# Packing sixteen experts' rows into twelve tiles, with f32 column tiles instead of split weights

## The edit

Each expert now owns 96 row slots, and sixteen times 96 slots make twelve tiles of 128, so that a tile holds rows of two experts. Gate/up and down use plain f32; each product is done per expert on a column tile of 32 or 64 columns of the stationary operand (tiles of kinds 0, 1 and 2 in turn have three, two and three of them). The splits of weights and rows are gone, and half of the turned rows is copied by ScalarE and half by VectorE. Six experts' weights are resident instead of four. The activation, its transpose and the output rows have one buffer where they had two. Rows past 96 of an expert go to spare tiles of 128, up to eleven, one at a time.

```diff
-TILES = 24
-SPARE = 8
-SPARE_SLOTS = (0, 3)
-SLOT = [0, 1, 2, 3] * 3 + [1, 2, 0, 3]
-NEXT = {8: 14, 9: 12, 10: 13, 11: 15}
-WS = 4
+CAP = 96
+NT = NE * CAP // P
+SPARE = 11
+TILES = NT + SPARE
+TAIL = NT - 2
+WS = 6
+SLOT = [0, 1, 2, 4, 3, 5, 0, 1, 2, 4, 3, 5, 1, 0, 2, 3]
+PIECES = [[(0, 0, 96, 0), (1, 96, 32, 0)], [(1, 0, 64, 32), (2, 64, 64, 0)], [(2, 0, 32, 64), (3, 32, 96, 0)]]
+COL_TILES = [[(0, 0, 64), (0, 64, 32), (1, 96, 32)], [(1, 0, 64), (2, 64, 64)], [(2, 0, 32), (3, 32, 32), (3, 64, 64)]]
...
-                load_gate_up(l, 2, 2)
-                load_down(l, 2, 2)
+                for e in (2, 3):
+                    load_gate_up(l, e, SLOT[e])
+                    load_down(l, e, SLOT[e])
                 sp.wait_ge(fn_x[0], at(fn_x, l, NTILE))
                 sp.wait_ge(spill[0], at(spill, l, 16 + 16 * NTILE))
                 for s in range(2):
                     sp.wait_ge(xg_in[s][0], at(xg_in[s], l, 16))
                 stand(sp)
-                load_gate_up(l, 3, 3)
-                load_down(l, 3, 3)
...
+                for e in (4, 5):
+                    load_gate_up(l, e, SLOT[e])
+                    load_down(l, e, SLOT[e])
+
+                for j in range(NT - 2):
+                    sp.wait_ge(gu_mm[0], at(gu_mm, l, j + 1))
+                    stand(sp)
+                    for e in range(AT_HAND, NE):
+                        if freed_by(e) == j:
+                            load_gate_up(l, e, SLOT[e])
...
-                def gate_up(n, s, i, between=None):
-
-                    pe.wait_ge(gu_dn[0], at(gu_dn, l, n * 2 + 1))
+                def gate_up(n, s, tiles):
+
+                    pe.wait_ge(xg_up[0], at(xg_up, l, n + 1))
                     pe.wait_ge(xg_dn[0], at(xg_dn, l, n + 1))
...
                     for k in range(DC):
...
-                        up, low = gu_high[s][k // 4][:, k % 4, :, :], gu_low[i][:, :, k, :]
-                        mm(bank(2 + s), xg_hi[s][:, k, :], up, start=(k == 0), stop=False)
-                        mm(bank(2 + s), xg_lo[s][:, k, :], up, start=False, stop=False)
-                        ins = mm(bank(2 + s), xg_hi[s][:, k, :], low, start=False, stop=(k == DC - 1))
+                        for i, lo, w in tiles:
+                            ins = mm(ps[lo:lo + w, 2 + s, :], xT[s][:, k, lo:lo + w], gu_w[i][:, :, k, :],
+                                     start=(k == 0), stop=(k == DC - 1), skip_group_check=True)
                     ins.then_inc(gu_mm[0], 1)
...
                     for a in range(2):
                         for k in range(2):
-                            ins = mm(bank(4 + 2 * s + a), ehT[s][:, P * k:P * k + P], down_w[i][:, k, 512 * a:512 * a + 512],
-                                     start=(k == 0), stop=(k == 1))
+                            for i, lo, w in tiles:
+                                ins = mm(ps[lo:lo + w, 4 + 2 * s + a, :], ehT[:, P * k + lo:P * k + lo + w], down_w[i][:, k, 512 * a:512 * a + 512],
+                                         start=(k == 0), stop=(k == 1), skip_group_check=True)
                     ins.then_inc(dn_mm[0], 1)
...
-                weights_high(0, 0, 0, 0, (0, 1))
...
-                        weights_low(e + 2, e % 2, SLOT[e + 2], (0, 1))
```

More of the change, by code:

```diff
@@ L81 @@
 END_BANKS = [0, 2, 4, 6, 0]
-DVE_LINKS = 62
+DVE_LINKS = 60
 NMIX = 12
@@ L114, in by_vector, with last_tile, use, freed_by @@
     return MIX_DVE.index((i, name)) + 1
+def last_tile(e):
+    return 3 * (e // 4) + (0, 1, 2, 2)[e % 4]
+def use(e):
+    return SLOT[:e].count(SLOT[e])
+def freed_by(e):
+    return last_tile(max(x for x in range(e) if SLOT[x] == SLOT[e]))
 def unit_no(i, name):
@@ L203, in hybrid_streaming_encoder @@
             "x_keep": [P, 4096],
[L204 to L209, removed]
+            "ew5": [P, 6144],
+            "xg_a": [P, 1024],
+            "acts": [P, 512],
+            "ew4": [P, 6144],
             "yo_a": [P, 1024],
@@ L316, in hybrid_streaming_encoder @@
         xres = [moe["x_keep"][:, D * t:D * t + D] for t in range(4)] + [moe["x_last"][:, :]]
-        xrow = [moe["rows_tok"][:, D * t:D * t + D] for t in range(4)] + [moe["yo_a"][:, :]]
+        xrow = [moe["ew5"][:, D * t:D * t + D] for t in range(4)] + [moe["yo_a"][:, :]]
         gain_mix = ksv[:, :, :].rearrange("p t n -> p (t n)")[:, 512:512 + D]
@@ L325, in hybrid_streaming_encoder @@
                    [moe_r["ew3"][:, 512 * k:512 * k + 512] for k in range(DC)]]
[L327 to L332, removed]
@@ L333, in hybrid_streaming_encoder @@
-        yo = [moe["yo_a"][:, :], moe["yo_b"][:, :]]
+        xg = [moe["xg_a"][:, :], moe["yo_b"][:, :]]
+        xT = [moe["xT"][:, D * i:D * i + D].rearrange("p (k n) -> p k n", k=DC) for i in range(2)]
+        hh = moe["acts"][:, 0:DE]
+        hp = pool_out_all[:, 0:DE]
+        ehT = pool_out_all[:, DE:DE + 2 * P]
+        yo, yo_spare = moe["yo_a"][:, :], moe["xT"][:, D:2 * D]
         gu_w = [moe[f"ew{i}"][:, 0:4096].rearrange("p (m k n) -> p m k n", m=2, k=DC) for i in range(WS)]
-        gu_low = [moe_r[f"ew{i}"][:, 0:4096].rearrange("p (m k n) -> p m k n", m=2, k=DC) for i in range(WS)]
@@ L342, in hybrid_streaming_encoder @@
-        share = {(w, t): moe["ew2"][:, P * i:P * i + P] for i, (w, t) in enumerate(((0, 2), (1, 2), (0, 3)))}
+        g1 = [moe["ew5"][:, D * t:D * t + D] for t in range(4)] + [moe["ew1"][:, 1296:2320]]
+        g2 = [moe["ew4"][:, D * t:D * t + D] for t in range(4)] + [moe["xT"][:, 0:D]]
+        share = {(w, t): moe["ew5"][:, 4096 + 2 * T + P * i:4096 + 2 * T + P * i + P] for i, (w, t) in enumerate(((0, 2), (1, 2), (0, 3)))}
         place = moe_r["ew0"][:, 1296:1296 + 2 * T].rearrange("p (i n) -> p i n", i=2)
-        y_high = [moe_r["yo_a"][:, :], moe_r["yo_b"][:, :]]
@@ L345, in hybrid_streaming_encoder @@
-        y_low = [moe_r["gu_hi_b"][:, D * i:D * i + D] for i in range(2)]
-        kept = [ap.bitcast(F32) for ap in (moe_r["gu_hi_b"][:, :], moe_r["yo_a"][:, :], moe_r["yo_b"][:, :], moe_r["ew0"][:, 1296:1296 + 2 * T])]
+        y_high = [moe_r["yo_b"][:, :], moe_r["yo_a"][:, :]]
+        y_low = [moe_r["ew4"][:, 4096 + D * i:4096 + D * i + D] for i in range(2)]
         ident = con[:, K_ID:K_ID + P]
@@ L368, in hybrid_streaming_encoder @@
         xres_d = dram("xres_d", [P, 4 * D])
-        kept_d = [dram(f"kept_d{i}", [P, n]) for i, n in enumerate((2 * D, D, D, 2 * T))]
         valid = con[:, K_VALID:K_VALID + 20].rearrange("p (t j) -> p t j", t=NTILE)
-        step128 = con[:, K_STEP:K_STEP + 5]
+        steps = con[:, K_STEP:K_STEP + 5]
         tile_no = con[:, K_TILE:K_TILE + SPARE]
-        e128 = con[:, K_E128:K_E128 + NE]
+        e_rows = con[:, K_E128:K_E128 + NE]
         iota = con[:, K_IOTA:K_IOTA + P]
@@ L525, in hybrid_streaming_encoder @@
         xsp_in = [sem(f"xsp_in{l}") for l in range(DEPTH)]
-        uses = [NE // WS + (SPARE // 2 if i in SPARE_SLOTS else 0) for i in range(WS)]
+        uses = [SLOT.count(i) + (SPARE if i == SPARE_SLOT else 0) for i in range(WS)]
         gu_in = [sem(f"gu_in{i}", 32 * uses[i]) for i in range(WS)]
         dn_in = [sem(f"dn_in{i}", 16 * uses[i]) for i in range(WS)]
-        xg_in = [sem(f"xg_in{s}", 16 * NE // 2) for s in range(2)]
+        xg_in = [sem(f"xg_in{s}", 16 * NT // 2) for s in range(2)]
         xg_tr = sem("xg_tr", TILES)
@@ L542, in hybrid_streaming_encoder @@
         yo_ev = sem("yo_ev", TILES - 2)
-        ys_wr = [sem(f"ys_wr{s}", 16 * (TILES // 2 - 1), start=16) for s in range(2)]
+        ys_wr = sem("ys_wr", 16 * (TILES - 2))
         gath = [sem(f"gath{t}", 32) for t in range(NTILE)]
@@ L787, in _ @@
                 stand(sp)
-                load_gate_up(l, 3, 3)
-                load_down(l, 3, 3)
-                for e in range(NE):
-                    if e + WS < NE:
-                        sp.wait_ge(gu_mm[0], at(gu_mm, l, e + 1))
-                        stand(sp)
[L795 to L799, removed]
+                for e in (4, 5):
[7 more added lines that the diff above has]
+                            load_gate_up(l, e, SLOT[e])
+                    if j:
+                        sp.wait_ge(dn_mm[0], at(dn_mm, l, j))
+                        stand(sp)
+                        for e in range(AT_HAND, NE):
+                            if freed_by(e) == j - 1:
+                                load_down(l, e, SLOT[e])
                 if l + 1 < DEPTH:
-                    sp.wait_ge(dn_mm[0], at(dn_mm, l, NE - 3))
+                    sp.wait_ge(dn_mm[0], at(dn_mm, l, NT - 2))
                     stand(sp)
@@ L804, in _ @@
                     first_cols(l + 1, 0)
-                    sp.wait_ge(dn_mm[0], at(dn_mm, l, NE - 2))
+                    small_loads(l + 1)
+                    sp.wait_ge(gu_mm[0], at(gu_mm, l, NT))
                     stand(sp)
[L807 to L812, removed]
-                    stand(sp)
[L814 to L818, removed]
-                        n = spare(it)
[L820 to L830, removed]
```

(221 more changed lines are left out.)

206 lines of the change are left out of this document (117 added, 89 removed).

## The program it belongs to

```python
def hier_moe(xn, p):
    lg = xn @ p["w_router_group"] + p["b_router_group"]          # 4 groups, top 1
    ...
    top_v, top_i = lax.top_k(le_g, TOP_K)                        # 2 of the group's 4 experts
    w_top = jax.nn.softmax(top_v, axis=-1) * p_grp
    ...
    for e in range(N_EXPERTS):                                   # 16
        h = jax.nn.silu(xn @ p["w_exp_gate"][e]) * (xn @ p["w_exp_up"][e])   # 1024 -> 256
        out = out + combine[..., e:e + 1] * (h @ p["w_exp_down"][e])         # 256 -> 1024
    return out
```

## Where the time went without the edit

| | before |
|---|---|
| median of three, us | 1352.38 |
| profiled execution, span, us | 1347.4 |
| TensorE matmul busy | 1277.2 us, 95% |
| TensorE weight load busy | 1033.6 us, 77% |
| VectorE busy | 905.2 us, 67% |
| ScalarE busy | 721.6 us, 54% |
| moved by DMA | 228.47 MB, mean 170 GB/s |
| weights of experts | 32 each of gate, up and down, 1024 KB each |

### Its profile

The page is one execution under the profiler, slowest core; times in us unless marked ns, Lnnn a source line. Parts: engine busy times, 40 slices in busy tenths (PEclk is TensorE's granted clock), DMA queues, the critical chain, the costliest instruction groups (busy, mean ns, idle before and its releaser), DMA issues.

```text
span 1347.4 us, 20192 instructions
## 1 busy us (share of the span) xinstructions
PE 1277.2 (95%) x7634; PEld 1033.6 (77%) x7634; DVE 905.2 (67%) x1372; ACT 721.6 (54%) x1168; POOL 251.8 (19%) x196
## 2 busy tenths in 40 slices
PE   7989988999999999999889999999999999999998
PEld 6787755999998767677577877569999977577764
DVE  5656856866666277887575476668666653878875
ACT  6337865755444355665442387566554534556551
POOL 0310040334330010100333000403433200200003
PEclk9999999999999999999989999999999999999999
DMA  8243030232325379998813100303232163899956
GB/s 274 71 140 105 1 125 1 70 96 87 102 88 234 145 285 404 413 412 291 279 63 104 47 3 1 126 1 87 79 121 92 63 255 124 342 398 417 408 213 215
DMA packets 93305, 228.47 MB, mean 170 GB/s; under 512 B 16459, under 2 KB 60517, under 8 KB 80230
## 3 DMA queue, kind: packets, MB, share of 16 engines
q1 hardware_dynamic: 81126, 179.42, 36.6%
q0 software_dynamic: 7904, 32.64, 6.7%
q10 hardware_dynamic: 4176, 15.09, 2.8%
HBM read 198.57 MB, written 33.79 MB: 172 GB/s over the span
## 4 chain that ended last, share of the span: by engine, by line
PE 43%; DVE 3%; ACT 3%; issue 1%; DMA 1%; ACTq 0%; PEldq 0%; DVEq 0%; POOLq 0%
PE ps L1581 4%; PE ps L1366 3%; PE ps L1365 3%; PE ps L1367 3%; PE ps L1557 2%; PE ps L1559 2%; PE ps L1558 2%; PE ps L998 2%; PE ps L1000 2%; PE ps L999 2%; PE ps L1343 1%; PE ps L1419 1%; PE ps L1199 1%; PE ps L1421 1%; PE ps L1420 1%
## 5 line engine op out<-in xcount | busy, mean ns | idle before, releaser
L2313 DVE TENSOR_TENSOR wr_r<-wr,work_r 128x512 fp32r<-128x512 f32 (+4 forms) x134 | 97.0, 751 | 25.1 <-ACT work_r L1686 22.3
L897 POOL DMA_INDIRECT rows_back<-xrow_d,row_of x32 | 34.6, 1082 | 421.9 <-PE ps L1542 220.0
L1365 PE MATMUL ps<-big_r,work_r 128*128 128x272 f32 x384 | 111.1, 289 | 0.0
L1367 PE MATMUL ps<-big_r,wr_r 128*128 128x272 f32 x384 | 110.9, 289 | 0.0
L1559 PE MATMUL ps<-ew_r,rows_tok_r 128*128 128x512 f32 x256 | 99.9, 390 | 0.0
L2313 DVE TENSOR_TENSOR ew_r<-ew,gu_hi_a_r 128x2048 fp32r<-128x2048 f32 x32 | 73.0, 2287 | 17.3 <-ACT gu_hi_a_r L2119 17.3
L865 POOL TENSOR_TENSOR gate_m<-wr 128x512 f32<-128x512 f32 x24 | 33.4, 1393 | 250.7 <-PE ps L1367 250.2
L999 PE MATMUL ps<-x_ybr_r,work_r 128*128 128x272 f32 x256 | 74.5, 291 | 0.0
L1886 ACT ACTIVATE work<-ps 128x272 f32<-128x272 f32 x72 | 28.5, 396 | 85.0 <-PE ps L1367 84.9
L1365 PEld LDWEIGHTS ps<-big_r,work_r 128*128 128x128 f32 x384 | 73.1, 190 | 0.0
L1367 PEld LDWEIGHTS ps<-big_r,wr_r 128*128 128x128 f32 x384 | 72.6, 189 | 0.0
(11 more groups left out here) (455 smaller groups left out, 3960.7 us busy)
## 6 DMA issues: line engine op xcount, KB each, us to landing
wr<-in_w_in SPq DMA_DIRECT2D x64, 512.0 KB, 4.8
ew<-in_w_exp_gate SPq DMA_DIRECT2D x32, 1024.0 KB, 6.7
ew<-in_w_exp_up SPq DMA_DIRECT2D x32, 1024.0 KB, 10.3
ew<-in_w_exp_down SPq DMA_DIRECT2D x32, 1024.0 KB, 9.7
wr<-in_w_out SPq DMA_DIRECT2D x16, 512.0 KB, 4.6
rows_d<-yo_a ACTq DMA_DIRECT2D x14, 512.0 KB, 8.1
rows_d<-yo_b ACTq DMA_DIRECT2D x14, 512.0 KB, 8.4
rows_d<-in_zeros POOLq DMA_DIRECT2D x10, 512.0 KB, 9.4
```

What stands on the lines that cost most here:

```text
L897: pool.indirect_dma_start(xg[:, e % 2, :], None, xrow_d, bass.IndirectOffsetOnAxis(ap=row_of[:, e:e + 1], axis=0)).then_inc(xg_in[e % 2][0 ...
L1365: mm(bank(b, HALF), hi, x_hi, start=(k == 0 and name in ("A11", "A12", "S1")), stop=False, skip_group_check=True)
L1367: ins = mm(bank(b, HALF), lo, x_hi, start=False, stop=(k == 3), skip_group_check=True)
L2313: return v_.tensor_tensor(o_, a, b, op)
```

## On the chip

Change in run time: +12.3%.

The kernel with the change takes 1517.95 us (median of four, 1515.46 to 1520.71); before it took 1351.74 us in the same comparison. The ratio is 1.1227, 95% interval 1.1207 to 1.1247: 12% slower, 166 us. The forecast was 1304 us.

A forecast was written before the change was run, and what follows sets the result against it. TensorE was taken to bound both layers' expert loops: 12 tiles of 11.7 us, 141 us, replace 165 us a layer, saving 24 each, 48 in all; with some 3 us taken back it gave 1304 us, range 1285 to 1332.

The forecast's parts named there:

- Bound by TensorE: Expert loop of both layers: TensorE decides, busy all 27 us of the stretch shown at a granted clock of 1.00.
- Column tiles of a step run side by side: Gate/up of each tile: a step's column tiles overlap, as in the router's matmuls, giving 16 x 0.43 = 6.9 us.
- Mixing widths should not drain the array: Expert products: 64- and 32-column stationary tiles alternate at 0.23 us with no gap, so mixed widths should cost nothing.
- the sum: Per tile in the expert loop: gate/up 6.9, down 3.4, the rest 1.4, together 11.7 us; 12 tiles cost 141 us.
- The rival: Eight of twelve tiles: 64-column tile and 32-column pair run in turn, 10.3 us more each, near 1469 us; slower 0.12.
- The other way to the slower side: Expert loop: an expert with over 96 rows would add serial spare tiles; no size given, chance of slower 0.12 overall.
- the likeliest case: Both expert loops with column tiles overlapping: 24 us saved a layer, 48 in all, some 3 us taken back, 1304 us.
- The two small terms: Loop starts: first row gather delayed 1 to 3 us a layer, later next-layer loads about as little; some 3 us in all.
- DMA stays below TensorE in the loop: Expert loop: some 48 MB of loads and rows take 117 us at 407 GB/s, below TensorE's 141 us.

## Afterwards

### Why the prediction was wrong

**The cause.** The time went up by 166 us because f32 matmuls on 64 columns and on 32 columns of the stationary operand did not run side by side on TensorE. In eight of the twelve tiles of a layer each step has one piece of 64 and two of 32 columns (mixed tiles). The profile shows two rounds a step, with a change of width between them: gate/up of such a tile takes 15.9 us and its down projection 7.6 us, where the tiles with two 64-column pieces take 7.1 and 3.65 us. That is 8.8 + 3.9 = 12.7 us in each of 16 tiles, 204 us, more than all that the packing saved. With those pieces cut into four of 32 columns, and nothing else changed, both products took 7.07 and 3.64 us and the kernel 1326.4 us instead of 1518.0, against 1350.1 us before.

**Bound by TensorE: right.** It is busy for all of 27 us in the middle of the loop, at a granted clock of 1.00. The weight splits that went away took 179 us off VectorE and 148 us off ScalarE and nothing off the loop, whose time TensorE filled before as well (busy 27.00 of 27 us).

**Column tiles of a step run side by side, taken from the router's matmuls: right, for one width.** Those were all 32 columns wide (sixteen passes through in 0.65 us). The same holds for two pieces of 64 (32 passes in 7.1 us) and for four of 32 (64 passes in 7.07 us) in gate/up, and in the down projection.

**"Mixing widths should not drain the array": the step that failed.** On it the overlap of the 64-column piece with the 32-column pair rested, and with it the 11.7 us that the sum gave to every tile; the mixed ones took 12.7 us more than their like of one width. The step was read from fp32r matmuls of 64 and 32 columns that alternate every 0.23 us with no gap. They show that one can follow the other, on the same columns, and say nothing of whether two run at once on different columns. That is what the sum needed. With the third piece left out, so that only one of 64 and one of 32 columns remained, the kernel still took 1519.9 us: it is the mixture, not the number. Even the narrower claim, that a change of width costs nothing, does not hold for these f32 matmuls: with all passes of one width put before those of the other in each product, the kernel took 1485.6 us, and a change of width measured 0.13 us. Why the fp32r matmuls of the kernel before alternated without it was not tried.

The Trainium skill, TensorEngine Tiling (Array Packing), section Tiling Modes, lists 128×64 and 128×32 as different configurations and states that changing the tiling mode, as opposed to the tile, drains TensorE. The f32 traces here agree: tiles of one width overlap, a change of width costs 0.13 us, and nothing overlaps across it. The fp32r matmuls of the kernel before, of 64 and 32 columns in turn every 0.23 us, show no such gap.

**The rival was named and given too small a chance.** The prediction priced the one-after-the-other case at 10.3 us more in eight of twelve tiles and 1469 us, with a chance of 0.12 for slower. The tiles lost 12.7 us, mostly since the price left out the two changes of width a step; 16 x 2.4 us is 38 of the 49 us that were missing. The other 11 are about the 10.5 us by which the two loops run slower than the sum even without mixed widths. The other way to the slower side, spare tiles for experts with over 96 rows, did not come up: no spare tile ran.

**The sum for the likeliest case was also too low, by 22 us.** The kernel with mixed tiles cut into four pieces of 32 columns is that case, and took 1326 us, not 1304. Part of it is arithmetic: 1352 less 48 plus the 3 us that were to be taken back is 1307, so the forecast left the 3 us out. The rest is seen at the end of the second loop, where that kernel is 22.3 us ahead of the kernel before instead of 45. A loop went from 166.3 to 147.5 us, 18.8 us less and not 24, 10.5 us in two loops: a tile takes 12.0 us, not 11.7, and there is a tail after the last. The two small terms, a later first gather of rows and later loads for the next layer, were put at "some 3 us in all" and came to as much as 15.2. At the start of the first loop TensorE waited 2.3 us for the first gather, while experts 2 and 3 were loading, and ran eight transposes; then two f32 matmuls that only keep it busy, four passes, took 3.4 us instead of 1.9 us, at a granted clock of 0.66 over those 5 us. Together the loop began 5.8 us late, about 2 us of which it had brought along. At the start of the second loop it was 1.7 us. Between the loops it lost another 7.7 us, while TensorE waited 13.3 us for work on the next layer's weights, whose load was issued later, behind the small loads, into a full DMA queue, and then ran at a granted clock of 0.50; no run put these loads back, so that they cost the 7.7 us is read from the waits and not shown. 10.5 + 7.5 + 7.7, less the 3 allowed for, is the 22.7 us between 45 and 22.3.

**DMA stays below TensorE in the loop: right.** Loads did not hold up the loop, even in the fast kernel with four pieces of 32 columns, where in a stretch of 27 us the DMA share was 1.02 at 422 GB/s and TensorE was busy 27.00 us.

### What to carry to other kernels

A column tile rode along free only beside tiles of its own width (seen for 64 and 32 columns in f32). Cut all pieces of a step to the narrowest width that is needed (four of 32 here, 7.07 us) rather than mix 64 and 32 (15.9 us), and if widths must be mixed, group them (14.0 us). Evidence for running one after another is no evidence for running at once: before a sum rests on overlap, find a row with exactly that mix, or run the smallest kernel that has it. And when a stage gets shorter, look at the loads that were timed by its old length: they decide how the next stage starts.

### What had not been expected of the hardware

- Passes of f32 on four 32-column pieces run at full overlap with 512 moving columns: 64 passes in 7.07 us, one round of four every 0.43 us.
- Two f32 pieces on disjoint columns, one of 64 and one of 32, did not overlap: 1.98 us a step for two passes each, 0.86 us for two of 64.
- One change between 64 and 32 columns cost 0.13 us in f32; in fp32r, one after the other in the same columns, no gap was seen (0.23 us from start to start).
- Some 2.3 us of waiting for the first gather, after steady work, and then eight f32 transposes (1.16 us) were followed by a granted clock of 0.66 over 5 us (495 to 500, in the kernel with the change and in the one with four pieces of 32 alike). At the start of the second loop of the former, 2.15 us of the same waiting left the clock at 1.00, so the wait alone does not tell whether it falls. In the latter, 13.3 us of idle time at the layer's end were followed by 0.50 over 10 us.
